# Odd heads' rows stored with the last chunk in front, products of neighbouring heads on different array tiles, queries first, and another operation for the third norm

**Trace summary.** The page is one execution under the profiler, slowest core; times in us unless marked ns, Lnnn a source line. Parts: engine busy times, 40 slices in busy tenths (PEclk is TensorE's granted clock), DMA queues, the critical chain, the costliest instruction groups (busy, mean ns, idle before and its releaser), DMA issues.

```text
span 395.0 us, 7940 instructions; the slowest of 8 cores (391.9 to 395.0 us)
## 1 busy us (share of the span) xinstructions
PE 377.9 (96%) x3226; PEld 288.1 (73%) x3226; DVE 232.9 (59%) x426; ACT 197.1 (50%) x344; POOL 96.5 (24%) x119
## 2 busy tenths in 40 slices
PE   8899999999998799999999999999999999999992
PEld 3699999999936498579997365656873776677761
DVE  1668969746673503553354430555148899998954
ACT  2529488646873466003463230433137597776821
POOL 3000000019799999904200000070000000000000
PEclk9999999999999969999999999999999999999998
DMA  6983330785772354663199999993789999999961
GB/s 154 308 286 115 107 108 2 198 289 183 246 260 108 110 158 164 214 212 108 47 309 323 346 335 275 292 315 124 254 259 305 321 331 343 316 328 346 352 72 30
DMA packets 18084, 88.43 MB, mean 224 GB/s; under 512 B 4416, under 2 KB 6720, under 8 KB 8064
## 3 DMA queue, kind: packets, MB, share of 16 engines
q1 hardware_dynamic: 18048, 87.92, 69.4%
HBM read 86.67 MB, written 1.24 MB: 223 GB/s over the span
## 4 chain that ended last, share of the span: by engine, by line
PE 72%; DVE 11%; ACT 6%; issue 3%; DMA 3%; SPq 3%; DVEq 0%; ACTq 0%
PE bank L785 33%; PE bank L924 15%; PE bank L748 9%; PE bank L740 9%; PE bank L754 4%; DMA state_sample<-sdelta 3%; SPq L512 3%; DVE ring_lo L1738 3%; ACT keys_by_token L1517 1%; ACT ff_hi L1426 1%; ACT a_in L1558 1%; ACT h L1444 1%; DVE state L2030 1%; DVE values L1767 1%; PE bank L1310 1%
## 5 line engine op out<-in xcount | busy, mean ns | idle before, releaser
L1738 DVE TENSOR_TENSOR ring_lo<-ring,ff_hi 128x2048 fp32r<-128x2048 f32 x28 | 63.4, 2287 | 6.4 <-ACT ff_hi L1426 6.3
L1426 ACT ACTIVATE ff_hi<-ring 128x2048 fp32r<-128x2048 f32 x28 | 53.2, 1912 | 9.2 <-PE bank L785 8.1
L1426 ACT ACTIVATE w_hi<-ring 128x1024 fp32r<-128x1024 f32 x24 | 24.9, 1053 | 38.7 <-PE bank L785 25.1
L1738 DVE TENSOR_TENSOR ring_lo<-ring,w_hi 128x1024 fp32r<-128x1024 f32 x19 | 25.4, 1348 | 23.0 <-ACT w_hi L1426 22.8
L785 PE MATMUL bank<-x_hi,w_hi 128*128 128x260 f32 x128 | 37.1, 290 | 0.0
L785 PE MATMUL bank<-x_hi,ring_lo 128*128 128x260 f32 x128 | 36.2, 283 | 0.0
L785 PE MATMUL bank<-x_lo,w_hi 128*128 128x260 f32 x128 | 36.1, 282 | 0.0
L623 POOL TENSOR_TENSOR conv_out<-conv_out,conv_tap 128x408 f32<-128x408 f32 x30 | 31.7, 1058 | 2.4
L740 PE MATMUL bank<-x_own,ring 128*128 128x96 f32 (+1 forms) x256 | 30.4, 276 | 0.0
L740 PEld LDWEIGHTS bank<-x_own,ring 128*128 128x128 f32 x256 | 29.5, 192 | 0.2
L619 POOL TENSOR_TENSOR conv_tap<-u,par 128x408 f32<-128x408 f32 x30 | 27.1, 903 | 0.0
(11 more groups left out here) (339 smaller groups left out, 857.5 us busy)
## 6 DMA issues: line engine op xcount, KB each, us to landing
ring<-w SPq DMA_DIRECT2D x75, 1024.0 KB, 7.6
x<-xT SPq DMA_DIRECT2D x4, 544.0 KB, 10.3
ring<-w SPq DMA_DIRECT2D x2, 512.0 KB, 9.6
mem<-memT SPq DMA_DIRECT2D x1, 1024.0 KB, 11.9
cache_k<-kT SPq DMA_DIRECT2D x1, 1024.0 KB, 15.4
cache_v<-v SPq DMA_DIRECT2D x1, 1024.0 KB, 17.8
consts<-cst SPq DMA_DIRECT2D x1, 412.0 KB, 8.7
g<-g SPq DMA_DIRECT2D x1, 288.0 KB
```

The source lines that it names most:

```text
L1426: A_(high, w, ACT.Copy).then_inc(S("w_hi"), 1)
L1738: TT(low, w, high.bitcast(f32), sub).then_inc(low_made(n)[0], 1)
```

**Timings so far.**

| | before |
|---|---|
| median of 3 runs | 396.57 us |
| profiled execution | 396.79 us, span 395.0 us on the slowest core (391.9 to 395.0) |
| granted TensorE clock, mean of each core | 0.987 on the slowest, 0.993 to 0.997 on the others |
| busy, TensorE / its weight loads | 377.9 us (96%) / 288.1 us (73%) |
| busy, VectorE / ScalarE / GpSimd | 232.9 (59%) / 197.1 (50%) / 96.5 us (24%) |
| DMA | 88.43 MB, mean 224 GB/s |
| share of the chain that ended last | PE 72%, DVE 11%, ACT 6% |

**Reference program.**

```python
q, k, v = short causal conv (width 4) + silu of x @ w_in's columns; q, k L2-normed
M = A + jnp.eye(C)                      # chunks of 64 rows, 4 heads, DK = DV = 128
sol = lax.linalg.triangular_solve(M, rhs, left_side=True, lower=True, unit_diagonal=True)
Wc, Uv = sol[..., :DK], sol[..., DK:]

def step(S, xs):                        # once per chunk, each head with its own S (128 x 128)
    w_, uv_, q_, aqk_, eg_, egc_, kt_ = xs
    U = uv_ - jnp.einsum('bhck,bhkv->bhcv', w_, S)
    o = eg_[..., None] * jnp.einsum('bhck,bhkv->bhcv', q_, S) + jnp.einsum('bhij,bhjv->bhiv', aqk_, U)
    S = egc_[..., None, None] * S + jnp.einsum('bhck,bhcv->bhkv', kt_, U)
    return S, o
...
h = layer_norm(DEEPNORM_ALPHA * h + xo, p['ln2_g'], p['ln2_b'])
ff = jnp.square(jax.nn.relu(h @ p['w_ff1'])) @ p['w_ff2']
y = layer_norm(DEEPNORM_ALPHA * h + ff, p['ln3_g'], p['ln3_b'])
```

**Change tried.** Odd heads (1 and 3) keep their rows shifted by one chunk of 64: the last chunk stands in front, in the first half of tile 0, and chunk c in half (c + 1) % 2. The sample's rows of odd heads stand in the second half of the last tile. So in every chunk the even heads' rows lie in one half of the partitions and the odd heads' in the other. `ws` writes two heads into each half of one bank (256 columns); `u` has 128 full partitions; `joins` takes 64 rows and 64 of the key's dimensions per product, eight products on four tiles of the array into two banks. `uv`, `wt`, the gates, the short convolution and the zeroed parts follow this layout. The queries' item comes first, before the gates and windows, from a load of the own columns straight into `xown`; the order of the first loads, the ring's later buffers (`JOINS`) and the warm-up count change with it. The memory tokens' high part is made within item gb rather than at the end of ga, and `MEM_PARTS`, the number of steps of their low part, is 2 rather than 4. The third norm takes VectorE's `bn_stats` on each half and one `bn_aggr`, in place of a sum on VectorE, squares on ScalarE and five small steps.

```diff
-WARM_UP = 7
+WARM_UP = 4
...
-ITEMS = [(f"k{h}", 4) for h in range(HEADS)] + [(f"v{h}", 4) for h in range(HEADS)] + [("q", 4)] \
+ITEMS = [("q", 4)] + [(f"k{h}", 4) for h in range(HEADS)] + [(f"v{h}", 4) for h in range(HEADS)] \
...
-JOINS = {FIRST_SLOT["gb"] + 2: 5, FIRST_SLOT["gb"] + 3: 4, FIRST_SLOT["branch_delta"]: 6, FIRST_SLOT["branch_delta"] + 1: 7}
+JOINS = {FIRST_SLOT["mk0"]: 5, FIRST_SLOT["mk1"]: 4, FIRST_SLOT["branch_delta"] + 1: 6, FIRST_SLOT["mv1"]: 7}
...
-PLAN = [("bd", 0, 2), 7, ("bdT", 0, 1), 4, ("bdS", 0, 1), 5, 7, ("kt", 0, 4), 2, ("kt", 4, 5), 3, ("kf", 0, 3), 2, ("kf", 3, 5),
+PLAN = [("bd", 0, 2), 4, 7, ("bdT", 0, 1), 4, ("bdS", 0, 1), 5, 7, ("kt", 0, 4), 2, ("kt", 4, 5), 3, ("kf", 0, 3), 2, ("kf", 3, 5),
...
-        ("wt", 0, 5), ("skip", 2, 3), ("uv", 0, 9), ("aqk", 0, 1), ("sws", 0, 1), ("ws", 0, 1), 1, ("so", 0, 1), ("ku", 0, 1), ("sku", 0, 1), 1]
+        ("wt", 0, 6), ("uv", 0, 5), ("aqk", 0, 1), ("sws", 0, 1), ("ws", 0, 1), 1, ("so", 0, 1), ("ku", 0, 2), ("sku", 0, 2), 1]
 for _c in range(1, CHUNKS):
     PLAN += [("ws", _c, _c + 1), 1]
     PLAN += [("o", 0, 1)] if _c == CHUNKS - 1 else [("cvr", 0, 1)] if _c == CHUNKS - 2 else []
-    PLAN += [("ku", _c, _c + 1), 1]
-PLAN += [("on", 0, 1), 1, ("cvn", 0, 1), 1, ("cvs", 0, 1), 4, ("cvz", 0, 1), ("onz", 0, 1)]
+    PLAN += [("ku", 2 * _c, 2 * _c + 2), 1]
+PLAN += [("on", 0, 1), 1, ("cvn", 0, 1), 1, ("cvs", 0, 1), 2, ("cvz", 0, 1), ("onz", 0, 1)]
...
+    def half_of(c, h):
+
+        return (c + h) % 2
+
+    def tile_of(c, h):
+
+        return c // 2 if h % 2 == 0 or c == CHUNKS else (c + 1) // 2 % LAST
+
+    def place_of(c, h):
+
+        return tile_of(c, h), half_rows(half_of(c, h))
+
+    def values_of(c):
+
+        return vb[:, c // 2].rearrange("p (c q) n -> p c q n", c=2)[:, c % 2]
...
-    MEM_PARTS = 4
+    MEM_PARTS = 2
...
+        load(xown[:], A["xT"][:, :, WINDOW - P:WINDOW], "own_loaded")
+        half_of(0, 0, "own_loaded")
+        half_of(0, 1, f"w_loaded{BUFFER[0]}")
+        load_w(1)
+        half_of(HALVED, 0, "first_loaded")
+        load(wbd[:], A["wbd"], "first_loaded")
         load(x[:, 0:2], A["xT"][:, 0:2], "x_loaded0")
         for i in range(1, 4):
             load(x[:, 2 * i:2 * i + 2], A["xT"][:, 2 * i:2 * i + 2], f"x_loaded{i}")
...
-        load_w(1)
+        load_w(3)
         load(u[:, :, UP:UP + CH], A["chist"], "const_loaded")
         load(ss[:], A["sdelta"], "const_loaded")
-        for s in range(2, RING):
-            load_w(s)
...
-                w_ready(s)
+                if (name, j) == ("q", 0):
+                    pe.wait_ge(S("own_loaded"), 32)
+                else:
+                    w_ready(s)
...
-            outs = (free("uv", k),) if t == LAST else free_two("uv", k)
-            inverse_ready(t)
-            pe.wait_ge(S("vt_taken"), t + 1)
-            for h in range(HEADS):
-                for c, out in enumerate(outs):
-                    rows = half_rows(c)
-                    ins = product(out[rows, h * P:(h + 1) * P], yinv[rows, t, h], vb[rows, t, h])
-            ins.then_inc(S("uv"), len(outs))
+            out = free("uv", k)
+            p = UV_ORDER[k]
+            if k == 0:
+                for t in range(TILES):
+                    inverse_ready(t)
+                pe.wait_ge(S("vt_taken"), TILES)
+            for c in ((CHUNKS,) if p == LAST else (2 * p, 2 * p + 1)):
+                for h in range(HEADS):
+                    t, rows = place_of(c, h)
+                    o = (2 * (c % 2) + h // 2) * P
+                    ins = product(out[rows, o:o + P], yinv[rows, t, h], vb[rows, t, h])
+            ins.then_inc(S("uv"), 1)
...
-        def from_state(out, t, c, state):
-
-            rows = half_rows(c)
-            return each_head(out[rows], lambda o, h: product(o, wt[:, t, h, rows], state[:, h]))
+        def from_state(out, c, state):
+
+            for h in range(HEADS):
+                t, rows = place_of(c, h)
+                pair = h // 2
+                ins = product(out[rows, pair * P:(pair + 1) * P], wt[:, t, h, slice(0, CHUNK) if t == LAST else rows], state[:, h])
+            return ins
 
         def outputs(out, n, state, u_, a, cols):
 
             for h in range(HEADS):
                 o = out[:, h * n:(h + 1) * n]
                 product(o, state[:, h], qe[:, h, cols], stop=False)
-                ins = product(o, u_[:, h], aqk[:, a, h, 0:n], start=False)
+                ins = product(o, u_[:, h // 2], aqk[:, a, h, 0:n], start=False)
             return ins
...
-        def joins(out, t, u_):
-
-            return each_head(out, lambda o, h: product(o, ktail[:, t, h], u_[:, h]))
+        def joins(outs, c, u_):
+
+            for pair in range(HEADS // 2):
+                for half in range(2):
+                    for side in range(2):
+                        h, dims = 2 * pair + side, half_rows(half)
+                        t, rows = place_of(c, h)
+                        ins = product(outs[side][dims, pair * P:(pair + 1) * P], ktail[rows, t, h, dims], u_[rows, pair])
+            return ins
...
-            pe.wait_ge(S("wt_taken"), 2 * (c // 4) + 2)
-            pe.wait_ge(*((S("state_new"), c) if c else (S("consts"), N_CONSTS + 4)))
-            from_state(out, c // 2, c, sp).then_inc(S("ws"), 1)
-
-        def ku(c):
-
-            out = free("ku", c)
+            pe.wait_ge(*((S("state_new"), 2 * c) if c else (S("consts"), N_CONSTS + 1)))
+            from_state(out, c, sp).then_inc(S("ws"), 1)
+
+        def ku(k):
+
+            if k % 2:
+                return
+            c = k // 2
+            outs = free_two("ku", k)
             pe.wait_ge(S("u_new"), c + 1)
-            joins(out, c // 2, ut[c % 2]).then_inc(S("ku"), 1)
+            joins(outs, c, ut[c % 2]).then_inc(S("ku"), 2)
...
+                if i == 1:
+                    evacuate("q")
...
-            act.wait_ge(S("y_sum"), i + 1)
-            A_(sqs[:, HALVES[i]], ff2_rows[:, HALVES[i]], ACT.Square, scale=D_MODEL ** -0.5, accum_out=stat[:, i, 1:2]).then_inc(S("y_sq"), 1)
             if i:
                 act.wait_ge(S("variance"), 4)
-                A_(stat[:, 0, 5:6], stat[:, 0, 5:6], ACT.Sqrt, bias=eps_ln[0:TOK]).then_inc(S("root"), 1)
...
-            own(V.tensor_copy(xown[:, two], x[:, two, WINDOW - P:WINDOW]))
...
+                step = CHUNK + QH
+                return r[:, SEQ - CHUNK + k:SEQ - CHUNK + k + 2 * step].rearrange("p (b n) -> p b n", n=step)[:, :, 0:CHUNK]
+
+            if h % 2:
+                first = dst[:, CHUNK:SEQ]
+                second = dst.rearrange("p (b n) -> p b n", n=CHUNK)[:, 0:CHUNKS + 2:CHUNKS + 1]
+            else:
+                first, second = dst[:, 0:SEQ], dst[:, SEQ:2 * SPAN]
...
+            if h % 2:
+
+                own(V.memset(dst[:, SEQ + CHUNK + DEC_SEQ:], 0.0))
...
-        def new_u(stage, c, t, dst, sem):
-
-            rows = half_rows(c)
-            dve.wait_ge(S(stage), c + 1)
-            dve.wait_ge(S("uv_taken"), 2 * t + 1 + c % 2)
-            dve.wait_ge(S("consts"), N_CONSTS + 4)
-            TT(dst[rows], vb[rows, t], heads(bank(stage, c)[rows]), sub).then_inc(S(sem), 1)
-
-        def new_state(stage, c, t, state, sem):
-
-            dve.wait_ge(S(stage), c + 1)
-            if c:
-                dve.wait_ge(S(sem), c)
-            for h in range(HEADS):
-                ins = STT(state[:, h], state[:, h], eglast[:, t, h, c % 2:c % 2 + 1], bank(stage, c)[:, h * P:(h + 1) * P], mul, add)
-            ins.then_inc(S(sem), 1)
+        def new_u(stage, i, c, dst, sem):
+
+            dve.wait_ge(S(stage), i + 1)
+            dve.wait_ge(S("uv_taken"), UV_COPIED[c // 2])
+            TT(dst[:], values_of(c), heads(bank(stage, i)[:, 0:2 * P]), sub).then_inc(S(sem), 1)
+
+        def new_state(stage, k, c, state, sem):
+
+            if k % 2:
+                return
+            dve.wait_ge(S(stage), k + 2)
+            if k:
+                dve.wait_ge(S(sem), k)
+            for side in range(2):
+                for pair in range(HEADS // 2):
+                    h = 2 * pair + side
+                    fade = eglast[:, tile_of(c, h), h, half_of(c, h):half_of(c, h) + 1]
+                    ins = STT(state[:, h], state[:, h], fade, bank(stage, k + side)[:, pair * P:(pair + 1) * P], mul, add)
+                ins.then_inc(S(sem), 1)
...
-            V.tensor_reduce(stat[:, i, 0:1], ff2_rows[:, HALVES[i]], X, add).then_inc(S("y_sum"), 1)
+            halves = sm[0:TOK, 320:332]
+            V.bn_stats(halves[:, 6 * i:6 * i + 6], ff2_rows[:, HALVES[i]]).then_inc(S("y_sum"), 1)
             if i == 0:
                 return
-            mean, neg, part, var, inv = (stat[:, 0, k:k + 1] for k in range(2, 7))
+            mean, inv = stat[:, 1, 4:5], stat[:, 1, 6:7]
             dve.wait_ge(S("y_sum"), 2)
-            own(V.tensor_scalar(mean, stat[:, 0, 0:1], stat[:, 1, 0:1], 1.0 / D_MODEL, add, mul))
-            own(V.tensor_scalar(neg, mean, -1.0, None, mul))
```

(89 more changed lines are left out.)

117 lines of the change are left out of this document (62 added, 55 removed).

**After the run.** The kernel now needs 1.2% more time.

The changed kernel took 400.86 us (median of 5 runs, 400.73 to 401.55) against 396.57 us before (395.92 to 397.12): the ratio is 1.0115, with a 95% interval of 1.0099 to 1.0130. It is slower by 4.3 us.

The account below looks back on a forecast made before the run. The prediction took TensorE to bound the kernel, busy 39.08 of 40.00 us in the recurrence. From 396.6 us, -9.5, +1.0 and -0.4 gave 387.7; 0.8 for small waits made the forecast 388.5 us, range 384.5 to 393.5.

Parts of the forecast that it names:

- tile pairs: Recurrence: state products and joins side by side save 1.05 us a chunk, about 9.5 us over nine, nearly all on the path.
- small waits: Recurrence: shorter products no longer cover VectorE's state update, adding 0.8 us.
- The start: Before the first window: loads delay it 8.8 us, the queries' item fills 7.6 us; net loss about 1 us.
- The clock: Recurrence: half clock through 30 us would give back some 15 us, about 403 us in all; chance of slower 0.07.
- The tail: After the last matmul, 7.20 us: the statistics operation saves two or three small steps, 0.4 us altogether.

**Why the prediction was wrong.**

It forecast 388.5 us and a gain; the kernel took 400.86 us, 4.3 us more than before. The main cause is the new order, the queries' item in front with the loads that it needs. With the order put back and all the rest of the change kept, the kernel takes 391.25 us; with the order alone on the kernel before, it takes 401.14 us against 396.01. The prediction priced the order at 1 us, as a matter of the start alone, and it took 9.6 us on top of the rest. The tile pairs and the norm were priced at a gain of 9.1 us (9.5 and 0.4, less 0.8 for small waits) and brought 4.8. These two misses, 8.6 and 4.3 us, make up the 12.4 us between forecast and result, but for the 0.6 us between two measurements of the kernel before (396.57 and 396.01). The order's cost has three parts:

- **A wait in the recurrence that moving the item made.** The prediction treated the new order as a matter of the first 20 us and put it at nothing in the recurrence; this is the step that failed. The plan counts filler pieces, and with four pieces (the queries') consumed at the start, every later stage meets items that stand four pieces further on. The memory items now begin in the third chunk of the recurrence and no longer in the fifth, and the second step of their low part is not made yet: TensorE stood still 2.2 us on a core at full clock and 2.56 us on five others, which then ran at half clock. With that low part made earlier, in VectorE's idle time (and one other low part moved from GpSimd to VectorE), the changed kernel takes 396.03 us: 3.8 us (by the ratios to the kernel before, 1.0115 and 1.0020) to 4.8 us (by the times) hang on that edit, 2.6 us of it in the recurrence of a core at full clock (40.8 to 38.2 us). The sum had 0.8 us for "new small waits" between the shorter products and the state update; this wait is of another kind, and the read that would have found it is which item the third chunk's pieces belong to.
- **The start.** Forecast: the windows start 8.8 us later, the item fills 7.6 us of it, net about 1 us. With only the order changed, the first window product came 9.2 us later (22.0 against 12.8 us, means of eight cores) and the stretch behind the recurrence was 6.7 us shorter (15.3 against 22.0). On cores at full clock up to there the recurrence began at 154.8 to 157.0 us (mean 155.9) against 147.2 to 148.5 (147.8), so the net cost was about 1.4 us: this term was nearly right. With the tile pairs in place it was larger: the recurrence began at 157.4 us on the one core at full clock up to there, against 146.4 to 147.7 (mean 147.0) with the order put back, and the stretch behind it was 6.7 us shorter (15.1 against 21.8), a net cost of about 3.7 us. Part of that may be this core's own: it stood still 1.3 us ahead of its second window, and core 0 did not.
- **The clock.** The prediction saw the danger of half clock in the recurrence's small tiles and gave it a price of 15 us at a small chance. It came elsewhere: of 71.7 us at half clock over eight cores, 20.4 us lie before 26 us, where TensorE waits for weights and x, 17.1 us behind the wait for the low part, 23.9 us around the start of the recurrence (138 to 164 us), and 10.2 us at 36 to 44 us. If half the length of a stretch is lost, that is 4.5 us a core, against 0.6 us before and 1.7 us with the order put back; the slowest core lost 6.8 us, the slowest of the kernel before 3.4 us. The small tiles of the recurrence are all there with the order put back, and no core fell in it after its first few microseconds (153 us); its cores took 385.5 to 389.7 us. The Trainium skill ("TensorE: Matmul & The Clock Gate", "HAM oscillation — how this bites in real kernels") describes how a kernel's waits for transfers make TensorE's clock fall again and again. The traces agree as far as the waits before 26 us go: spare products (results never read) in these waits took the half-clock time there from 20.4 to 6.8 us in one execution each, and the mean granted clock over all executions from 0.984 to 0.989. But the time stayed at 400.83 us, so as a cure it failed here.

The gain from the tile pairs was forecast as 9.5 us. The mechanism was right: the state's products ran at 71 ns a record (4.5 us for 64 on a core at full clock, from start to start, without the wait) and the joins at 36 ns, as derived from the earlier stages of the same form (70 and 36). The mis-sized term is what they replace. The 134 and 139 ns a record of the kernel before came from the busy time of groups, which counts in each batch of eight the whole 282 ns of the last joins record, though the records follow each other more closely; from start to start they took 113 ns (7.2 us for 64) and 119 ns. So a chunk saves 0.34 + 0.38 us and not 1.05, nine some 6.5 us. In the eight chunks that is 5.8 us, and with the order put back the recurrence got 5.0 us shorter (42.3 to 37.2 or 37.3 us at full clock); part of the rest went to the filler, twelve products of which took 1.62 to 1.63 us behind the small tiles and 1.54 to 1.60 before. Elsewhere the gates' turning cost 1.0 us (22 records of 4 columns, 2.09 us, instead of 10 of 8 columns in 1.08 us). With the order put back, the earliest core at full clock ends at 385.5 us against 391.9; of these 6.4 us the slowest core keeps 4.8, for the half-clock time over eight cores is 27.3 us against 10.2.

The tail was forecast right: 0.4 us (7.2 to 6.8 us between the last matmul and the end).

What stays open: whether the gates' turning in 22 records of 4 columns causes the half-clock stretches at 28 to 44 us. They lie in all five kernels with the shifted rows (on 3, 3, 3, 3 and 6 of eight cores), each beginning 0.0 to 1.4 us after that stage, and in neither of the two without; the stage itself was not changed in any run. Where the spare products lose their time is open too: on top of the early low part they cost 3.1 us, with the same mean granted clock (0.990 and 0.989).

**What to carry to other kernels.**

When an item moves in a schedule that counts pieces, list for every later wait which item's pieces now stand beside it; the cost can sit 150 us behind the edit. Where the slowest of eight cores is the metric, compare all cores over all executions: one core's row, or the clock of one profiled execution, can mislead by a microsecond or more. A step that is tied to a chunk (the memory tokens' low part, its second half behind the second state update) should be put as early as its own inputs allow, since its users may come sooner after the next change. To size what a batch of short products costs, take the time from start to start of its neighbours and not the group's busy time, which counts the last record of every batch in full (282 ns here, where records followed each other at 119 ns).

**What the runs showed of the hardware.**

- VectorE and GpSimd slow each other in element-wise work on SBUF. The same step of 1024 columns took VectorE 1.42 us beside GpSimd's steps of 408 columns and 2.98 us while GpSimd ran its own of 1024 columns; GpSimd's steps of the convolution took 1.85 to 1.93 us beside VectorE's low parts and 0.87 to 1.06 us otherwise. The Trainium skill ("GPSIMD Engine Reference", "Specifications") says that the two share their SBUF interfaces where VectorE has two SBUF inputs; the trace agrees, since the low part reads two.
- On four 64x64 tiles of the array the joins' records followed each other at 36 ns, against 119 ns for those of whole products, so twice the records took about 60% of the time.
- With the same instructions, cores of one execution ended up to 6.6 us apart (392.9 and 399.5 us), most of it by half-clock stretches of 3.4 us: the first core had one ahead of the tail, the last had four.
- Half clock came right behind a busy stage too: 18 stretches of 3.4 us in five kernels began 0.0 to 1.4 us after 22 records of 4 columns that took 2.09 us, and on none of 16 cores of the two kernels with 10 records there. That the stage is the cause is not shown.
